# Small loads and gate products behind the first units, row broadcasts from 72 transposed rows, and nested remaining expert pairs in a decoder-layer kernel

**Profile.** How to read it: one execution, slowest core, us unless ns; L and a number is a source line. 1 busy time by engine, 2 the same in 40 slices (tenths; PEclk the granted TensorE clock), 3 DMA queues, 4 the chain that set the end, 5 groups by cost and what they waited for, 6 DMA issues and landing times.

```text
span 1467.7 us, 28619 instructions
## 1 busy us (share of the span) xinstructions
PE 1170.3 (80%) x12166; PEld 881.2 (60%) x12166; DVE 555.5 (38%) x1313; ACT 332.0 (23%) x640; POOL 4.7 (0%) x29
## 2 busy tenths in 40 slices
PE   4999999999999998877676767676767676767673
PEld 4999888998999985454344434443444344434441
DVE  3775545887769764221211121112111211121111
ACT  2555444356563431100000000000000000000001
POOL 1000000000000000000000000000000000000000
PEclk9999999999999989998889888988898889888987
DMA  5555323434448878999999999999999999999993
GB/s 130 164 183 175 122 81 101 126 115 144 134 154 286 288 293 359 425 427 429 429 429 429 428 428 429 428 428 428 429 428 428 427 429 429 429 428 428 429 429 154
DMA packets 109218, 471.85 MB, mean 321 GB/s; under 512 B 12940, under 2 KB 82788, under 8 KB 85476
## 3 DMA queue, kind: packets, MB, share of 16 engines
q1 hardware_dynamic: 106320, 470.50, 80.0%
q10 hardware_dynamic: 2836, 0.45, 0.2%
HBM read 469.88 MB, written 1.05 MB: 321 GB/s over the span
## 4 chain that ended last, share of the span: by engine, by line
DMA 46%; PE 45%; DVE 4%; issue 2%; ACT 1%; SPq 1%; DVEq 0%; ACTq 0%
DMA ybuf<-in_w_up 29%; DMA ring<-in_w_up 16%; PE bank L857 9%; PE acc L658 8%; PE acc L659 8%; PE acc L660 8%; PE bank L834 2%; PE bank L878 2%; DVE ring_parts L1208 1%; PE acc L888 1%; DMA dsk<-in_ssd_d 1%; PE bank L651 1%; PE acc L651 1%; PE bank L727 1%; PE bank L767 1%
## 5 line engine op out<-in xcount | busy, mean ns | idle before, releaser
L1611 DVE SCALAR_TENSOR_TENSOR tmpu<-acc,bank 128x128 f32<-128x128 f32 x63 | 18.1, 288 | 654.5 <-ACT acc L1134 654.4
L658 PE MATMUL acc<-hbuf_parts,ring_parts 128*128 128x256 f32 x704 | 204.4, 290 | 0.0
L659 PE MATMUL acc<-hbuf_parts,ring_parts 128*128 128x256 f32 x704 | 200.1, 284 | 0.0
L660 PE MATMUL acc<-hbuf_parts,ring_parts 128*128 128x256 f32 x704 | 199.9, 284 | 0.0
L857 PE MATMUL bank<-ybuf,acc 128*32 128x256 f32 x1344 | 196.7, 454 | 0.0
L1208 DVE TENSOR_TENSOR ring_parts<-ring,ring_parts 128x1024 fp32r<-128x1024 f32 x136 | 160.4, 1221 | 70.3 <-ACT ring_parts L987 70.3
L987 ACT ACTIVATE ring_parts<-ring 128x1024 fp32r<-128x1024 f32 x136 | 135.8, 1047 | 31.9 <-DMA ring<-in_w_branch 24.6
L857 PE MATMUL bank<-ring,acc 128*32 128x256 f32 x1344 | 97.7, 450 | 56.1 <-DMA ring<-in_w_up 42.1
L1132 ACT ACTIVATE cbm<-bank 128x256 f32<-128x256 f32 x63 | 24.1, 383 | 509.9 <-PE bank L857 509.9
L658 PEld LDWEIGHTS acc<-hbuf_parts,ring_parts 128*128 128x128 f32 x704 | 135.9, 193 | 4.6 <-issue 4.5
L659 PEld LDWEIGHTS acc<-hbuf_parts,ring_parts 128*128 128x128 f32 x704 | 135.9, 193 | 0.0
(11 more groups left out here) (342 smaller groups left out, 1703.1 us busy)
## 6 DMA issues: line engine op xcount, KB each, us to landing
ybuf<-in_w_up SPq DMA_DIRECT2D x41, 2048.0 KB, 38.0
ring<-in_w_in SPq DMA_DIRECT2D x52, 1024.0 KB, 5.2
ring<-in_w_gate SPq DMA_DIRECT2D x21, 2048.0 KB, 33.7
ring<-in_w_up SPq DMA_DIRECT2D x21, 2048.0 KB, 38.1
mbuf<-in_w_down SPq DMA_DIRECT2D x21, 2048.0 KB, 36.2
ring<-in_w_down SPq DMA_DIRECT2D x21, 2048.0 KB, 36.6
hbuf<-in_w_gate SPq DMA_DIRECT2D x20, 2048.0 KB, 33.6
ybuf<-in_w_down SPq DMA_DIRECT2D x20, 2048.0 KB, 36.5
```

The lines of the kernel that those rows point to most:

```text
L658: pe.matmul(to, ah, bh, start=start, stop=False)
L659: pe.matmul(to, ah, bl, start=False, stop=False)
L660: return pe.matmul(to, al, bh, start=False, stop=stop)
L1611: dve.scalar_tensor_tensor(gt1[:, j, :, :], tht[:, j, :, :], 1.0, tr[:, :, 0:64], ALU.add, ALU.mult)\
```

**Old kernel.**

| | before |
|---|---|
| time, median of 3 runs | 1469.56 us (1468.37 to 1473.41) |
| the profiled execution: time, span | 1469.86 us, 1467.7 us |
| TensorE busy | 1170.3 us (80%) |
| VectorE busy | 555.5 us (38%) |
| ScalarE busy | 332.0 us (23%) |
| granted TensorE clock, mean | 0.921 |
| DMA, mean over the span | 321 GB/s |
| chain that ended last | DMA 46%, TensorE 45%, VectorE 4%, issue 2% |

**Task.**

```python
h = _rmsnorm(x, norm1_w[layer])
a_q, a_k, a_v, a_f, s_z, s_xbc, s_dt, m_q, m_k, m_v, m_i, m_f, m_o, g_raw = [
    h @ w for w in jnp.split(w_in, SPLIT_POINTS, axis=-1)]
# forgetting attention (FoX), 16 heads
F = jnp.cumsum(jax.nn.log_sigmoid(f_logit), axis=1).transpose(0, 2, 1)
logits = logits + F[:, :, s0:s1, None] - F[:, :, None, :s1]
# SSD, 16 heads
a_cum = jnp.cumsum(dt * A, axis=2)
seg = a_cum[:, :, :, None] - a_cum[:, :, None, :]
# mLSTM, 4 heads
D = jnp.where(causal, b[..., :, None] - b[..., None, :] + ib[..., None, :], -jnp.inf)
# gated sum of the three branches, then top-2 experts of one of eight groups of eight
u = gates0 * (y_att @ w_branch[0]) + gates1 * (y_ssd @ w_branch[1]) + gates2 * (y_ml @ w_branch[2])
x = x + u @ w_out
x = x + _hier_moe(_rmsnorm(x, norm2_w), ...)   # silu(xb @ w_gate[e]) * (xb @ w_up[e])) @ w_down[e]
return _rmsnorm(x, final_norm_w)
```

**Change tried.** The load of `norm1_w` gets its own semaphore and comes first; the other small parameters are transposed after x. The sum of squares of the second half of x moves to ScalarE. Blocks 0, 1 and 2 are issued ahead of the gate loads, and the gate products stand behind unit 3, the cumulated sums behind unit 6. The values per key, high and low parts side by side, are transposed once into 72 rows behind unit 10 (`rows`), and a broadcast is one matmul of a 0/1 column (`select`) with these rows, in place of one matmul for each part and 128 keys. On TensorE the remaining pairs are nested in the conditions of the last pair.

```diff
-    follow[4].append(("sums", 0))
+    follow[3].append(("small", 0))
+    follow[6].append(("sums", 0))
+    follow[10].append(("rows", 0))
 
     u0 = first["z"]
...
@@ -168,7 +169,8 @@
         mneg = sb("mneg", [P, 256])
         eps = sb("eps", [P, 1])
         pc = sb("pc", [P, 2, 112])
-        prow = sb("prow", [112, 2, P])
+        prow_rows, rows = sb_two("prow_rows", [112, 384])
+        prow = prow_rows[:, 0:256].rearrange("p (i n) -> p i n", i=2)
         n2 = sb("n2", [P, KC])
         dsk = sb("dsk", [P, KC])
         wsm = sb("wsm", [P, KC, 40])
@@ -294,7 +296,8 @@
 
         par_in = sem("par_in")
         gate_in = sem("gate_in")
-        x_in = sem("x_in")
+        n1_in = sem("n1_in")
+        x_in = [sem(f"x_in{t}") for t in range(NT)]
         rt_in = sem("rt_in")
         w_in_sem = [sem(f"w_block{i}") for i in range(RING)]
...
@@ -464,21 +472,21 @@
                 sp.dma_start(dst, expert(w, e)).then_inc(landed, 16)
 
             for t in range(NT):
-                sp.dma_start(xs[:, t, :], x[0, t * P:(t + 1) * P, :]).then_inc(x_in, 16)
+                sp.dma_start(xs[:, t, :], x[0, t * P:(t + 1) * P, :]).then_inc(x_in[t], 16)
             for n, (kind, i, c) in enumerate(BLOCKS):
                 if n >= RING:
                     sp.wait_ge(proj, LAST[n - RING] + 1)
                 sp.dma_start(ring[:, n % RING, 0, :, :],
                              blk_src[kind](i, c).rearrange("(c p) n -> p c n", p=P)).then_inc(w_in_sem[n % RING], 16)
-                if n == 0:
+                if n == RING - 1:
 
                     col = 0
...
@@ -589,10 +597,8 @@
         @block.tensor
         def _(pe):
             pe.wait_ge(consts, CONSTS)
-            pe.wait_ge(par_in, PAR_IN)
-            for i, n in enumerate((104, 112)):
-                mm = pe.transpose(SC[0][:, 112 * i:112 * i + n], prow[0:n, i, :], ident[0:n, 0:n])
-            mm.then_inc(par_turned, 1)
+            pe.wait_ge(n1_in, 16)
+            pe.transpose(SC[0][:, 224:232], prow[0:KC, 0, :], ident[0:KC, 0:KC]).then_inc(n1_turned, 1)
             for t in range(NT):
                 pe.wait_ge(x_norm, t + 1)
                 for c in range(KC):
@@ -600,14 +606,11 @@
                                       ident[:, :])
                     if c % 4 == 3:
                         mm.then_inc(h_turned, 1)
-
-            pe.wait_ge(gate_in, GATE_IN)
-            pe.wait_ge(h_ready, 4)
-            for t in range(NT):
-                for c in range(KC):
-                    mm = pe.matmul(SC[0][:, 256 + 40 * t:256 + 40 * t + 40], hraw[:, c, P * t:P * t + P], wsm[:, c, :],
-                                   start=(c == 0), stop=(c == KC - 1))
-                mm.then_inc(small_done, 1)
+            pe.wait_ge(n1_in, 16)
+            pe.wait_ge(par_in, PAR_IN)
+            for i, n in enumerate((104, 112)):
+                mm = pe.transpose(SC[0][:, 112 * i:112 * i + n], prow[0:n, i, :], ident[0:n, 0:n])
+            mm.then_inc(par_turned, 1)
 
             def x1_turn(t, half):
...
@@ -645,12 +648,9 @@
                          (OUT0 + 5, 2): [(x1_logits, 0, 0)], (OUT0 + 5, 5): [(x1_logits, 1, 0)],
                          (OUT0 + 6, 2): [(x1_turn, 0, 1)], (OUT0 + 6, 6): [(x1_logits, 0, 1)]}
 
-            def row_of(to, t, col, start, stop):
-
-                for part, of in enumerate((cols_hi, cols_lo)):
-                    mm = pe.matmul(to, of[:, t, col:col + 1].to_broadcast([P, P]), identr[:, :],
-                                   start=start and part == 0, stop=stop and part == 1)
-                return mm
+            def row_of(to, n, col, start, stop):
+
+                return pe.matmul(to, select[:, col:col + 1].to_broadcast([72, P]), rows[0:72, 0:n], start=start, stop=stop)
 
             def product(to, a, b, start, stop):
 
@@ -691,24 +691,37 @@
                 for job, *of in router_in.get((u, KC - 1), ()):
                     job(*of)
                 for stage, h in FOLLOW[u]:
-                    if stage == "sums":
+                    if stage == "small":
+                        pe.wait_ge(gate_in, GATE_IN)
+                        for t in range(NT):
+                            for c in range(KC):
+                                mm = pe.matmul(SC[0][:, 256 + 40 * t:256 + 40 * t + 40], hraw[:, c, P * t:P * t + P],
+                                               wsm[:, c, :], start=(c == 0), stop=(c == KC - 1))
+                            mm.then_inc(small_done, 1)
+                    elif stage == "sums":
 
                         pe.wait_ge(small_v, SMALL_GL)
                         pe.matmul(TR[:, 128:164], tri[:, :], gl[:, 0, :], start=True, stop=True)
                         pe.matmul(TR[:, 192:228], ones[:, :], gl[:, 0, :], start=True, stop=False)
                         pe.matmul(TR[:, 192:228], tri[:, :], gl[:, 1, :], start=False, stop=True).then_inc(cum_done, 1)
+                    elif stage == "rows":
+                        pe.wait_ge(cols_ready, 5)
+                        for t in range(NT):
+                            mm = pe.transpose(TR[0:72, T + P * t:T + P * t + P],
+                                              cols[:, t, :, :].bitcast(F32).rearrange("p a h -> p (a h)"), ident[:, :])
+                        mm.then_inc(cols_turned, 1)
                     elif stage == "fox_a":
                         s = SC[h % 2]
                         if h == 0:
                             pe.wait_ge(*FREED[FIRST["z"] - 1])
-                            pe.wait_ge(cols_ready, 5)
+                            pe.wait_ge(rows_ready, 2)
                         if h >= 2:
                             pe.wait_ge(fox_masked, 2 * (h - 1))
                         q = slice(64 * (h % 2), 64 * (h % 2) + 64)
+                        row_of(s[:, 0:384], 384, h, True, True)
                         for lo, qs, nk in ((0, slice(P, T), T), (T, slice(0, P), P)):
-                            pe.matmul(s[:, lo:lo + nk], qT[q, h // 2, qs], kT[q, h // 2, 0:nk], start=True, stop=False)
-                            for t in range(nk // P):
-                                mm = row_of(s[:, lo + P * t:lo + P * t + P], t, h, False, t == nk // P - 1)
+                            mm = pe.matmul(s[:, lo:lo + nk], qT[q, h // 2, qs], kT[q, h // 2, 0:nk], start=False, stop=True,
+                                           skip_group_check=True)
                         mm.then_inc(fox_scores, 1)
...
@@ -750,9 +763,7 @@
                             pe.wait_ge(ssd_seg, 2 * (h - 1))
                         else:
                             pe.wait_ge(fox_masked, 32)
-                        for t in range(NT):
-                            mm = row_of(s[:, P * t:P * t + P], t, 20 + h, True, True)
-                        mm.then_inc(ssd_bc, 1)
+                        row_of(s[:, 0:T], T, 20 + h, True, True).then_inc(ssd_bc, 1)
                     elif stage == "ssd_c":
                         pe.wait_ge(ssd_w, h + 1)
                         pe.wait_ge(ssd_x, h // 2 + 1)
@@ -788,9 +799,7 @@
                             for i in range(2):
                                 pe.matmul(SC[0][:, lo:lo + nk], qT[:, 2 * h + i, qs], kT[:, 2 * h + i, 0:nk],
                                           start=(i == 0), stop=(i == 1))
-                        for t in range(NT):
-                            mm = row_of(SC[1][:, P * t:P * t + P], t, 16 + h, True, True)
-                        mm.then_inc(ml_scores, 1)
+                        row_of(SC[1][:, 0:T], T, 16 + h, True, True).then_inc(ml_scores, 1)
                     elif stage == "ml_b":
                         pe.wait_ge(ml_w, ML_W * (h + 1))
                         if h:
@@ -945,9 +954,6 @@
                 with pe.Fori(0, sixes) as g:
                     for q in range(3):
                         whole_pair(g, q)
-            for q in range(2):
-                with pe.If(rest > q):
-                    whole_pair(sixes, q)
 
             def last_pair(q):
 
@@ -958,15 +964,18 @@
             with pe.If(rest < 1):
                 last_pair(0)
             with pe.If(rest > 0):
+                whole_pair(sixes, 0)
                 with pe.If(rest < 2):
                     last_pair(1)
                 with pe.If(rest > 1):
+                    whole_pair(sixes, 1)
                     last_pair(2)
 
 
         @block.scalar
         def _(act):
-            rows = ((0, 0, norm1_w[0], KC), (0, 8, ssd_conv_w[0].rearrange("k n -> (k n)"), 64),
+            act.dma_start(prow[0:KC, 0, :], norm1_w[0].rearrange("(r p) -> r p", p=P)).then_inc(n1_in, 16)
+            rows = ((0, 8, ssd_conv_w[0].rearrange("k n -> (k n)"), 64),
                     (0, 72, ssd_conv_b[0], 16), (0, 88, ssd_norm_w[0], 8), (0, 96, ml_norm_w[0], 8),
                     (1, 0, ml_conv_w[0].rearrange("k n -> (k n)"), 64), (1, 64, ml_conv_b[0], 16),
                     (1, 80, gate_bias[0], 24))
@@ -976,8 +985,12 @@
...
+            act.wait_ge(x_in[1], 16)
```

(153 more changed lines are left out.)

12 lines of the change are left out of this document (removed).

**Estimate beforehand.** In each touched stretch the end waits for TensorE or the loads it releases; start 7.5, row broadcasts net 16 and tail 6.5 sum to 30 us, so 1469.5 less 30 is 1439.5 us, between 1430 and 1450.

**Outcome.** Faster: a run takes 2.2% less time than it did.

The changed kernel takes 1436.66 us (median of four runs, 1436.39 to 1440.88) against 1469.74 us in the runs of the kernel before that were made with it: 33.1 us less, a ratio of 0.978 with a 95% interval of 0.977 to 0.980.

The account below looks back on a forecast made before the run.

Parts of the forecast that it names:

- the transposes and copies added: Row broadcasts: the added transposes and copies cost 1 us, leaving the broadcasts a net saving of 16 us.
- The start: Kernel start: first unit waits for x, its norm and block 0 alone, beginning 14 us earlier; net 7.5 us saved.
- The way to a slower kernel: Start: small loads behind three blocks land late, holding TensorE at the fourth unit, 35 us against 30, 1474 us; slower 0.02.
- The FoX broadcasts: FoX heads: one broadcast over 384 columns replaces six, saving 0.7 us in each of 16 heads, 11.4 us.
- The SSD and mLSTM broadcasts: SSD and mLSTM heads: one broadcast replaces four, 0.46 us in 20 heads, 9.2 us; counted as 5.5 for VectorE.
- The tail: After the last up load: nested pairs let the path fall straight through, saving 6.5 of 7.41 us of issue.

**Why the prediction was right, and where it was not.**

**The sum.** Forecast were 30 us less, 1439.5 us; measured 33.1 us less, 1436.7 us, well inside the range. The main cause is work and waits taken from TensorE's path at three separate places. Put back one part at a time in the changed kernel, all the old broadcasts together cost 15.1 us, the old order of the start 9.5 us and the jumps at the tail 8.4 us, together 33.0 us of the 33.1. They add up because the expert loads begin when the trunk has ended, and the trunk's lead of 24.4 us at the residual was still there, as 25.8 us, when the last load landed. That the total came within 3 us is in part luck: the start, FoX and the tail each gave about 2 us more than counted, and SSD with mLSTM 3.7 us less. For the transposes and copies added, 1 us was counted and no run took them out alone. From the first unit to the first FoX matmul the lead shrank from 13.4 to 9.2 us, of which 3.66 us were the gate products, so about half a microsecond is left for them (an estimate).

**The start: counted as 7.5 us, measured 9.5.** The step was right: the first unit waited for the slowest small load (TensorE idle for 10.4 us), and with the loads behind three blocks and the gate products behind the fourth unit it began at 18.84 us instead of 32.23. With only this order put back TensorE waited 11.8 us for the small loads again and the kernel took 1446.1 us. Two things subtracted from the gain were mis-sized, 4.5 us for the gate products and 2 us for a second unit at the slow rate. The gate products took 3.66 us. And no second unit ran slowly: TensorE's matmuls went from 0.41 to 0.28 us at 24.55 us, 5.7 us after its first unit had begun, where the kernel before had worked for 12 us, from 25.39 to 37.3 us, before the same step. The way to a slower kernel that it named, small loads landing too late behind the blocks and holding TensorE at the fourth unit, did not occur: the gate products started straight behind the fourth unit with no wait.

**The FoX broadcasts: counted as 11.4 us, measured 13.6 in the stage.** TensorE was busy throughout this stage (110.0 of 110 us before, 99.3 of 99.3 after), so it paid for each matmul. A head's broadcasts and scores took 0.63 + 0.59 + 0.42 + 0.37 = 2.01 us in the chain that ended last and now take 0.18 + 0.85 = 1.03. The 0.18 us for one broadcast over 384 columns was forecast rightly; what was not seen is that the score matmuls (four in the trace), which no broadcast parts any longer, went from 1.05 to 0.85 us. Some 0.15 us a head come back in the unit's first matmul behind them (0.17 to 0.32 us). With the FoX part alone put back, scores to outputs took 104.4 us against 90.8, and the first addition to the residual came 12.3 us later. That kernel as a whole took 1466.8 us, 30.2 more: the other 18 us arose in the expert loop, where TensorE waited 44.6 us in issue and the packets of instructions rose from 43 to 124. With all broadcasts put back there were 44 packets and 15.1 us in all, so the 18 us are not the broadcasts' cost; that they come from where the loop's code lies is not shown.

**The SSD and mLSTM broadcasts: counted as 5.5 us, measured about 1.8. This is the step that failed.** The step said that the one broadcast saves TensorE 0.46 us a head, and that 5.5 us of it reach the time past VectorE. Two things were wrong in it. First the price: the prediction took 0.46 us a head from the FoX rows (four old broadcasts 0.59 us), 9.2 us for 20 heads. In SSD the four took 0.49 us and the new one 0.22, so 0.27 us a head, about 5.4 us for 20 heads if the mLSTM heads save as much (an estimate). Then the share that reaches the time: the prediction cut 9.2 to 5.5 us because VectorE was busy for 72.24 of 85 us, and so still counted on room. VectorE also waited 10.9 us there for ScalarE, so its line was full to 83.1 of 85 us, as TensorE's was with 84.47. With TensorE's work cut the stage stayed as long (63.6 us from the first to the last SSD output before, 64.2 after), and TensorE idled for 4.2 us, 3.4 of them waiting for VectorE's low parts of the blocks. With the SSD broadcasts alone put back the kernel took 1437.4 us against 1436.7, and these outputs spanned 63.5 us. The 1.8 us for SSD and mLSTM together is how much later the residual came when their broadcasts were put back besides those of FoX. That VectorE holds the stage is shown by a run that left one of its convolution steps out of the mLSTM q and k units: the span from the first to the last SSD output fell by 4.5 us, to 59.7, and TensorE was busy for all of it.

**The tail: counted as 6.5 us, measured 8.4.** The step was right: after the last up load TensorE spent 7.41 us in issue while it jumped over two pairs not needed, and with those pairs nested 0.23 us were left. With the jumps put back the issue was 7.53 us and the kernel 1445.1 us. The count kept back about 1 us of the 7.41 as a precaution, which was not needed, and over 1 us more came from the gate products (5.45 us instead of 6.04) and from a last load that landed 0.7 us earlier.
The Trainium skill, in "Runtime: NRT & Kernel Launch", section "Instruction fetch mechanics", says that a taken branch to a page outside those held forces a fetch by DMA before execution can go on. The trace agrees at the tail: the jumps brought 4 packets of instructions more in the whole kernel (47 against 43) and the 7.3 us of issue.

**What to carry to other kernels.**

Before counting a saving on one engine, add to each other engine's busy time its waits for a third one: where this sum already fills the stage nearly, as 72.24 and 10.9 of 85 us did here, the saving becomes idle time. Take the price of a matmul from the stage in which it stands: four old broadcasts took 0.59 us among the FoX scores and 0.49 us in SSD. Loads that only a later step needs belong behind the first blocks, and a condition that is false in the usual case belongs where its code need not be jumped over once the last data is in. When a change alters the code ahead of a loop, compare the packets of the instruction queue as well as the time, so that waits for instructions inside the loop (some 18 us here, with 81 packets more) are not booked to the work that was changed.

**What the runs showed of the hardware.**

The same expert loop ran with some 8 packets of instructions a turn in one kernel and with next to none in the others. With the FoX broadcasts alone put back, in code ahead of the loop, the instruction queue moved 124 packets (2.03 MB, 16.4 KB each) against 43, 81 more in ten turns, TensorE waited 44.6 us in issue, and the kernel took 1466.8 us. With more old matmuls put back it was 44 packets and 1451.8 us. What decides between the two was not tested.

TensorE reached its faster rate 5.7 us after its first unit had begun in the changed kernel, where transposes had run from 9.84 us and 5 us of idling lay between; in the kernel before, with transposes from 11.38 us and 10.4 us of idling, only after 12 us of work.
